# Sample attention spread over the neighbouring projection passes, and the output projection in two passes

**Profile.** How to read it: one execution, slowest core, us unless ns; L and a number is a source line. 1 busy time by engine, 2 the same in 40 slices (tenths; PEclk the granted TensorE clock), 3 DMA queues, 4 the chain that set the end, 5 groups by cost and what they waited for, 6 DMA issues and landing times.

```text
span 3394.7 us, 60578 instructions
## 1 busy us (share of the span) xinstructions
PE 3196.1 (94%) x24426; PEld 3024.6 (89%) x24426; DVE 1904.9 (56%) x2631; ACT 1317.7 (39%) x1920; POOL 201.9 (6%) x238
## 2 busy tenths in 40 slices
PE   7999999998799799998899699999999999999996
PEld 5789999996589799995299589999999999999996
DVE  4544244424766547746212788888888885322224
ACT  5433233325333445433022555555555553321222
POOL 0000000001231000001111000000000001100012
PEclk9999999999799999999899899999999999999998
DMA  7553333332200455767622333433333334432323
GB/s 266 167 182 89 90 90 93 93 82 65 74 2 1 146 161 181 232 210 285 246 94 93 125 109 115 123 118 115 114 121 118 118 118 146 139 106 93 106 93 113
DMA packets 434854, 426.96 MB, mean 126 GB/s; under 512 B 21499, under 2 KB 396556, under 8 KB 426719
## 3 DMA queue, kind: packets, MB, share of 16 engines
q1 hardware_dynamic: 419802, 345.07, 32.9%
q0 software_dynamic: 12352, 69.55, 5.8%
q10 hardware_dynamic: 2576, 10.62, 0.9%
HBM read 391.48 MB, written 33.95 MB: 125 GB/s over the span
## 4 chain that ended last, share of the span: by engine, by line
PE 81%; DVE 8%; issue 4%; DMA 3%; ACT 2%; POOL 2%; ACTq 0%; DVEq 0%; SPq 0%; POOLq 0%
PE ps L2294 21%; PE ps L2716 14%; PE ps L2545 9%; PE ps L2685 8%; PE ps L2687 8%; PE ps L2686 8%; PE ps L2291 4%; PE ps L2640 2%; DMA cache<-in_cache_mem_k 1%; DVE w_low L1489 1%; PE ps L2442 1%; ACT w_high L896 1%; PE ps L2473 1%; DVE cache L1991 1%; PE ps L2346 1%
## 5 line engine op out<-in xcount | busy, mean ns | idle before, releaser
L1489 DVE TENSOR_TENSOR w_low<-w_raw,w_high 128x1024 fp32r<-128x1024 f32 x324 | 396.5, 1225 | 747.9 <-ACT w_high L896 747.7
L2685 PE MATMUL ps<-set_high,w_hi 128*128 128x260 f32 x2464 | 701.6, 285 | 14.9 <-DVE set_low L2106 8.9
L2687 PE MATMUL ps<-set_high,w_lo 128*128 128x260 f32 x2464 | 699.2, 284 | 0.0
L2686 PE MATMUL ps<-set_low,w_hi 128*128 128x260 f32 x2464 | 699.2, 284 | 0.0
L896 ACT ACTIVATE w_high<-w_raw 128x1024 fp32r<-128x1024 f32 x324 | 343.0, 1060 | 712.2 <-PE ps L2294 375.6
L2685 PEld LDWEIGHTS ps<-set_high,w_hi 128*128 128x128 f32 x2464 | 467.1, 190 | 17.5 <-DVE set_low L2106 9.3
L2687 PEld LDWEIGHTS ps<-set_high,w_lo 128*128 128x128 f32 x2464 | 468.0, 190 | 0.0
L2686 PEld LDWEIGHTS ps<-set_low,w_hi 128*128 128x128 f32 x2464 | 466.7, 189 | 1.2 <-issue 1.2
L2294 PE MATMUL ps<-x_high,w_high 128*128 128x260 f32 x2080 | 418.2, 283 | 5.5 <-DVE w_low L1489 4.5
L2294 PE MATMUL ps<-x_low,w_high 128*128 128x260 f32 x2080 | 418.3, 283 | 0.0
L2294 PE MATMUL ps<-x_high,w_low 128*128 128x260 f32 x2080 | 417.4, 282 | 0.0
(11 more groups left out here) (475 smaller groups left out, 5616.9 us busy)
## 6 DMA issues: line engine op xcount, KB each, us to landing
w_raw<-in_w_in SPq DMA_DIRECT2D x96, 512.0 KB
raw<-in_ffn_w_up SPq DMA_DIRECT2D x176, 256.0 KB, 2.9
raw<-in_ffn_w_gate SPq DMA_DIRECT2D x176, 256.0 KB, 3.2
raw<-in_ffn_w_down SPq DMA_DIRECT2D x176, 256.0 KB, 2.9
w_raw<-in_w_out SPq DMA_DIRECT2D x64, 512.0 KB
w_raw<-in_xa_wq SPq DMA_DIRECT2D x64, 512.0 KB
w_raw<-in_xa_wk SPq DMA_DIRECT2D x32, 512.0 KB
w_raw<-in_xa_wv SPq DMA_DIRECT2D x32, 512.0 KB
```

The lines of the kernel that those rows point to most:

```text
L1489: dve.tensor_tensor(w_low[:, slot], w_raw[:, (g.slab0 + jj) % RAW], w_high[:, slot].bitcast(F32), ALU.subtract).then_inc(sem("w_low_ready" ...
L2685: pe.matmul(ps[:, bank, 0:HALF], high, set_high[:, kp, x], start=kp == 0, stop=False)
L2686: pe.matmul(ps[:, bank, 0:HALF], high, set_low[:, kp, x], start=False, stop=False)
L2687: ins = pe.matmul(ps[:, bank, 0:HALF], low, set_high[:, kp, x], start=False, stop=kp == KP - 1)
```

**Starting point.**

| | before |
|---|---|
| time, median of 3 runs | 3403.95 us |
| profiled execution | 3396.29 us |
| its span | 3394.7 us |
| granted TensorE clock, mean | 0.972 |
| TensorE busy | 3196.1 us (94%) |
| VectorE busy | 1904.9 us (56%) |
| ScalarE busy | 1317.7 us (39%) |
| GpSimd busy | 201.9 us (6%) |
| TensorE's share of the chain that ended last | 81% |
| waits on key-tile DMAs in that chain | 1% |
| `L2640`, the samples' value products, in that chain | 2% |

**Task.**

```python
D_MODEL = 2048; SEQ = 512; DEC_BATCH = 8; N_MEM = 256; XA_HEADS = 4; XA_HEAD_DIM = 512

def cross_attn(xn, mk, mv, p):
    B, L, _ = xn.shape
    q = (xn @ p['xa_wq']).reshape(B, L, XA_HEADS, XA_HEAD_DIM)
    s = jnp.einsum('blhd,bmhd->bhlm', q.astype(F32), mk.astype(F32)) * (XA_HEAD_DIM ** -0.5)
    pr = jax.nn.softmax(s, axis=-1)
    o = jnp.einsum('bhlm,bmhd->blhd', pr.astype(mv.dtype), mv).reshape(B, L, XA_WIDTH)
    return o @ p['xa_wo']

def decoder_layer(x, ..., mk, mv, p):
    m, ... = mixer(rmsnorm(x, p['norm_mix_pre']), ...)
    x = x + rmsnorm(m, p['norm_mix_post'])
    c = cross_attn(rmsnorm(x, p['norm_xa_pre']), mk, mv, p)
    x = x + rmsnorm(c, p['norm_xa_post'])
    f = swiglu(rmsnorm(x, p['norm_ffn_pre']), p)
    return x + rmsnorm(f, p['norm_ffn_post']), ...
```

**Change tried.**

- The output projection runs in two passes of 32 slabs, first over tokens 0..255 (`x1_high`, `x1_low`), then over 256..519 with the samples in it. Its weights are streamed and split twice.
- The query transposes go into the two query passes, and the 8 key transposes behind slabs 18 to 25 of the second.
- Keys and values of the samples share one ring of six 1 MB slots. Three key tiles are loaded in the first query pass between the four stores of `x_mid`.
- The first 5 of the 16 key tiles are scored in the second query pass, one head behind each slab from slab 10; the other 11 stay between the prompt's steps.
- The samples' softmax, value products (one tile behind each of the slabs 8 to 23) and turns go into the first output pass.
- The sum of squares of the output projection goes from GpSimd to ScalarE and VectorE, by group; the first group is weighed by its norm in the second pass.

The diff, cut to its core:

```diff

```

More of the change, by code:

```diff
@@ L343, in build @@
         kv_rows = at("kv_rows", [P, MT, D], F32, H1 + NC * M * 4)
+        x1_high, x1_low = (at(n, [P, NC, GN[1]], F32R, group_at[k]) for k, n in enumerate(("x1_high", "x1_low")))
+        x0_high, x0_low = (at(n, [P, NC, GN[0]], F32R, XH + k * NC * GN[0] * 4) for k, n in enumerate(("x0_high", "x0_low")))
+        RING0 = XH + 2 * NC * GN[0] * 4
+        ring = [at(f"ring{k}", [P, D], F32, RING0 + k * D * 4) for k in range(4)]
+        assert XL <= RING0 and RING0 + 4 * D * 4 <= H0
         top[0] = H0
-        cache = more("cache", [P, 3, D])
+        ring += [more(f"ring{k}", [P, D]) for k in (4, 5)]
+        q_wide1 = more("q_wide1", [P, D])
         probs_t = more("probs_t", [P, MT, SEQ])
         probs = more("probs", [P, TT, M])
+        assert top[0] <= H1
+        RN = len(ring)
+        q_wide = [at("q_wide0", [P, D], F32, X_IN), q_wide1]
+        top[0] = X_IN + 4 * TB + (NC + 1) * B * 4
+        stats = more("stats", [P, 3, TT * XH_])
+        s_stats = more("s_stats", [P, 4])
         s_scores = more("s_scores", [P, MT, B * XH_])
         eye_b = more("eye_b", [P, B, B])
[L350 to L360, removed]
+        s_probs = more("s_probs", [P, M])
+        assert top[0] <= nc.sbuf_usable_end and X_IN + D * 4 <= X_IN + 4 * TB
+        spread = at("spread", [P, MT, B, XH_, B], F32, CONV + 3 * TB)
+        qs_rows = at("qs_rows", [P, D], F32, RING0 + 3 * D * 4)
+        os_rows = at("os_rows", [P, D], F32, H0 + 2 * D * 4)
         x_mid = nc.dram_tensor("x_mid", (P, NC * T), F32, kind="Internal").ap()
@@ L547, in piece @@
             return next((c for c in range(NC) if p0 + 4 * c // 3 == p), None)
+        SCORE0 = 10
+        SCORED = 5
+        K_TURN0 = 18
+        VALUE0 = 8
+        WEIGH0 = 6
         O_BANK = g_out[0].acc(1) * 4
@@ L670, in _, with load_keys, load_values, load_query @@
             pool.dma_start(xs_rows2[0:B, :], i["x_sample"][:, 0, :]).then_inc(sem("xs_rows"), 16)
[L672 to L691, removed]
+            def load_keys(t):
+                pool.dma_start(ring[t % RN][:], i["cache_mem_k"][0, t // MT, t % MT * P:(t % MT + 1) * P].rearrange("m h d -> m (h d)")).then_inc(sem(f"ring{t % RN}"), 16)
+            def load_values(k):
+                t = B * MT + k
+                pool.dma_start(ring[t % RN][:], i["cache_mem_v"][0, k // MT, k % MT * P:(k % MT + 1) * P].rearrange("m h d -> m (h d)")).then_inc(sem(f"ring{t % RN}"), 16)
+            def load_query(b):
+                pool.dma_start(q_wide[b % 2][:], q_mid[b:b + 1, :].to_broadcast([P, D])).then_inc(sem(f"q_wide{b % 2}"), 16)
+            pool.wait_ge(sem("slab_used"), g_q[0].slab0)
             for c in range(0, NC, 4):
@@ L712, in _ @@
             pool.wait_ge(sem("q_mid"), 16)
-            for b in range(B):
-                if b >= 2:
-                    pool.wait_ge(sem("s_scored"), (b - 1) * MT)
[L716 to L723, removed]
-                else:
[L725 to L729, removed]
+            pool.wait_ge(sem("new_summed"), 2)
+            load_query(0)
+            pool.wait_ge(sem("x_mid"), 64)
+            pool.wait_ge(sem("norm_low"), 2 * NC)
+            pool.dma_start(kv_rows[:], o["p_mem_k"][0, 0].rearrange("(t p) h d -> p t (h d)", p=P)).then_inc(sem("k_rows"), 16)
+            load_query(1)
+            for t in range(3, RN):
+                load_keys(t)
+            for t in range(RN, 2 * B * MT):
+                k = t - B * MT
+                b = (t - 3) // 2
+                if t % 2 and b < B:
+                    pool.wait_ge(sem("s_scored"), (b - 1) * MT)
+                    load_query(b)
+                if k < 0:
+                    pool.wait_ge(sem("s_scored"), t - RN + 1)
+                    load_keys(t)
+                else:
+                    if k < RN:
+                        pool.wait_ge(sem("s_scored"), t - RN + 1)
+                    else:
+                        pool.wait_ge(*after("s_valued", k - RN + 1))
+                    load_values(k)
             for c in range(FF):
@@ L1227, in _ @@
                     new_high(1, piece(p - 1, 7))
+                if p >= 10 and p % 8 == 2:
+                    query_row(p // 8 - 1)
             for p in range(SLABS):
@@ L1231, in _ @@
                     new_root(1)
[L1232 to L1237, removed]
+                    query_row(3)
+                if K_TURN0 < p <= K_TURN0 + NC // 2:
+                    key_turned(p - K_TURN0 - 1)
             act.dma_start(kv_rows[:], o["p_mem_v"][0, 0].rearrange("(t p) h d -> p t (h d)", p=P)).then_inc(sem("v_rows"), 16)
@@ L1278, in load_x, with take_o, sample_exponentials, sample_rows @@
                               x_mid[:, 2 * kp * T:(2 * kp + 2) * T]).then_inc(sem(f"x_in{kp % 2}"), 16)
[L1280 to L1283, removed]
+            def take_o(k, j):
+                g = O_GROUP[k]
+                b = acc_ready(g_o[k], 0, j)
+                acc = ps[:, b:b + 2, 0:GN[g]]
+                act.wait_ge(sem("post_added"), (2 + k) * DB + j)
+                act.activation(post_sq[:, :, 0:GN[g]], acc, ACT.Square).then_inc(sem("post_squared"), 1)
+                act.activation(xa_out[:, 2 * j:2 * j + 2, GROUP[g]], acc, ACT.Copy).then_inc(sem("acc_taken"), 1)
+            def sample_exponentials():
+                act.wait_ge(*after("s_max", 1))
+                act.activation(s_probs[0:B * XH_], ps[0:B * XH_, 2, 0:M], ACT.Exp, bias=s_stats[0:B * XH_, 1:2], scale=SCALE,
+                               accum_out=s_stats[0:B * XH_, 2:3]).then_inc(sem("s_exp"), 1)
+            def sample_rows():
+                act.wait_ge(*after("s_valued", B * MT))
+                act.wait_ge(sem("s_scored"), B * MT)
+                for k in range(2):
+                    ins = act.activation(os_rows[0:B, k * 2 * 512:(k + 1) * 2 * 512].rearrange("p (h d) -> p h d", h=2), ps[0:B, 2 + 4 * k:4 + 4 * k, :], ACT.Copy)
+                ins.then_inc(sem("os_rows"), 1)
+            def sample_high():
+                act.wait_ge(*after("os_turned", 1))
+                act.activation(x0_high[:, :, SEQ // 2:GN[0]], ps[:, 2, 0:NC * B].rearrange("p (c b) -> p c b", b=B), ACT.Copy).then_inc(sem("s_o_high"), 1)
             def first_high(n):
@@ L1295, in first_high @@
                 act.activation(w_hi[k][:, 6:14], w_sums[n % 2][:].rearrange("p s a c -> p (s a) c"), ACT.Copy).then_inc(sem("w_high"), 1)
[L1297 to L1307, removed]
+            for p in range(SLABS):
+                split_high(g_o[0], 0, p + SPLIT)
+                if p == 3:
+                    sample_exponentials()
+                if p == VALUE0 + B * MT:
+                    sample_rows()
+                if p == VALUE0 + B * MT + 2:
+                    sample_high()
+                if p % SL == SL - 1:
+                    take_o(0, p // SL)
+            for p in range(SLABS):
+                if p + SPLIT < SLABS:
+                    split_high(g_o[1], 0, p + SPLIT)
+                else:
+                    first_high(p + SPLIT - SLABS)
+                if p == 3:
+                    post_root(2)
+                if p == 8:
+                    act.wait_ge(sem("x_mid"), 64)
+                    act.wait_ge(sem("s_scored"), B * MT)
+                    load_x(0)
+                    load_x(1)
+                if p % SL == SL - 1:
+                    take_o(1, p // SL)
             def high_of_raw(n, k):
@@ L1917, in scale_q, with sample_score @@
                 dve.tensor_tensor(q_t[g][:, 2 * j:2 * j + 2], ps[:, b:b + 2, 0:GN[g]], r, ALU.mult).then_inc(sem("acc_taken"), 1)
+            def sample_score(k, h):
+                b, c = k // MT, k % MT
+                if h == 0:
+                    dve.wait_ge(sem(f"ring{k % RN}"), 16 * (k // RN + 1))
+                    dve.wait_ge(sem(f"q_wide{b % 2}"), 16 * (b // 2 + 1))
+                hd = D // XH_
+                tile = ring[k % RN][:, h * hd:(h + 1) * hd]
+                ins = dve.tensor_tensor_reduce(tile, tile, q_wide[b % 2][:, h * hd:(h + 1) * hd], 1.0, 0.0, ALU.mult, ALU.add,
+                                               s_scores[:, c, b * XH_ + h:b * XH_ + h + 1])
+                if h == XH_ - 1:
+                    ins.then_inc(sem("s_scored"), 1)
             for p in range(SLABS):
@@ L1963, in _ @@
                     scale_q(1, p // SL)
-            def two(t):
-                return t.rearrange("p (h t) -> p h t", h=2)
+                if SCORE0 <= p < SCORE0 + SCORED * XH_:
+                    sample_score((p - SCORE0) // XH_, (p - SCORE0) % XH_)
             def row_max(h, t):
@@ L2001, in _ @@
             normalize(0, TT - 1)
-            for k in range(EARLY):
-                sample_scores(k)
             for h in range(XH_):
@@ L2016, in _ @@
             R = B * XH_
-            dve.wait_ge(*after("s_turned", 1))
-            link(dve.tensor_reduce(s_stats[0:R, 0:1], ps[0:R, 0, 0:M], AX_X, ALU.max))
```

(155 more changed lines are left out.)

108 lines of the change are left out of this document (46 added, 62 removed).

**Forecast.** TensorE was the limit, except between query and output projections, where VectorE waits for key tiles. Gains together 28 us, against costs of 5 and 2 us, net 21 to 24 us off: 3380 us, range 3362 to 3397 us.

**Effect.** Run time stayed within half a per cent, down by 0.25%.

The changed kernel takes 3392.4 us (median of 10 runs, 3386.1 to 3397.14) against 3402.18 us (10 runs, 3395.94 to 3407.8) for the kernel before on the same chip: a ratio of 0.9975, 95% interval 0.9964 to 0.9986. It is faster by about 0.25%, or 8 to 10 us, and not by the 21 to 24 us that were forecast; the time lies near the upper end of the stated range.

The account below looks back on a forecast made before the run.

Parts of the forecast that it names:

- The phase between the query passes and the output projection: From 1541 to 1639 us: five tiles taken out and a deep ring shrink it about 17 us, transposes' gain included.
- the hand-overs around the samples' value products: Between the value products, the phase before and the output projection: about 6 us of hand-overs fall to about 1 us.
- What bounds the attention stage: Between the projections, VectorE waits for key tiles; afterwards about 60 us of VectorE work against about 62 us of TensorE's.
- Late weight slabs: In the query passes, added key and query loads delay weight slabs: a cost of 5 us.
- The second output pass: In the output projection, the second pass's start and extra small steps cost 2 us.
- The norm behind the last pass: At the end, half the norm's weighing and half the 3.41 us reciprocal are already done: about 6 us gained.
- The way to a slower kernel that the prediction named: GpSimd's traffic slows weights; TensorE waits some 8 us more in all four passes, ending about 3408 us; slower: chance 0.08.

**Why the prediction missed.**

The prediction had a gain of 21 to 24 us: three gains of 17, 5 and 6 us less two costs of 5 and 2 us. The measured gain is some 9 us, and the traces size each term. They are single executions, so a microsecond or so of each stage is variation. The phase with its hand-overs came out 6.3 us under its forecast, the norm 4.2 us and the second output pass 2.7 us; less 0.9 us that the late slabs cost under theirs, that is the whole of the 12 us between 21 and 9 us.

- **The phase between the query passes and the output projection, and the hand-overs around the samples' value products: forecast 17 and 5 us less, measured 15.7 us for the two. This is the step that failed most.** The 15.7 us are made of three parts. The transposes' own stretch fell from 11.7 to 3.1 us, and 4.4 us of it came back behind the slabs of the query passes. The attention stage fell by only 6.0 us, from 84.8 to 78.8 us. And 5.5 us of hand-overs went: with the value products put back in one piece ahead of the two output passes the stage from the attention's end on took 255.8 us, woven in 250.3 us. But these hand-overs stand ahead of the first value product, at 1634 to 1639 us, and the prediction's phase ran to 1639 us, so they were already in it. Within its own bounds the phase came out near the forecast, 15.5 us net of the transposes, and for the further 5 us nothing was left: the 4.1 us between the last value product and the output projection did go, but a slab and a value tile in turn take 6.59 us where they take 6.43 us apart, and the small transposes now stand in the passes too.
- **What bounds the attention stage.** The prediction saw VectorE and its waits for key tiles as the limit there, and the trace of the kernel before bears that out. It put what was left for VectorE at about 60 us, though five tiles of 2.8 us out of 65.8 us leave 52 us; the trace has 51.1 us. What it did not name are the hand-overs between TensorE, ScalarE and VectorE that remain when VectorE has room: in the changed kernel TensorE is busy 65.4 us in the stage, as before, and waits 13.5 us. With no tile scored early the stage took 83.0 us, 4.1 us more, though the five tiles are 12.2 us of work for VectorE. With the score instructions cut to 16 of 512 channels, 171 in place of 686 ns, it still took 72.5 us.
- **Late weight slabs: forecast 5 us, measured 4.1 us, and 2.6 to 4.7 us in three other traces with the same loads. This step was about right.** The cause is a burst of 7 MB on GpSimd's queue near slab 2 of the second query pass. With the same loads spread over the pass, the query passes took 199.9 us in place of 206.2 us, and 2.3 us more than the 197.6 us before.
- **The second output pass: forecast 2 us with its small steps, measured 4.7 us.** Two passes with the value products in one piece took 255.8 us where one pass took 251.1 us. The number of matmuls is the same, 1536, but those of 256 and 264 columns start 120 and 122 to 122.5 ns apart where those of 260 start 119.0 ns apart, and one more sum stands in the passes. The one pass, as it is written, takes all eight banks of PSUM, so there was no weaving without the second pass, and the two nearly cancel: the stage from the attention's end on gained 0.8 us.
- **The norm behind the last pass: forecast 6 us, measured 1.8 us to the program's last matmul.** The work did shrink as forecast: weighing a chunk takes VectorE 487 ns in place of 754 ns, 4.3 us over 16 chunks, and the reciprocal 1.81 us in place of 3.41 us. But the last sum now waits 2.2 us for the squares that ScalarE makes of the last block, where before it ran on from the last slab, and so it ended 5.0 us after the last slab and not 2.7 us. Of the rest, 1.8 us are seen at the last matmul (1502.2 against 1504.0 us behind the last slab); four other traces with the same code there took 1501.5 to 1505.4 us, so this term is known to within some 3 us only.

The chain of waits of the changed kernel shows that end (start, us, what):

```profile
1888.81 0.60 ACT post_sq L1290
1889.41 0.04 issue
1889.46 1.90 PE ps L2761 x4
...
1892.30 1.81 DVE ssum L1898
```

and that of the kernel before:

```profile
1885.29 2.73 PE ps L2657 x12
```

The main cause of the measured outcome: TensorE bounds these stages and nothing was taken from its work. The change took about 20 us out of three places (8.7 us between the passes and the attention, 6.0 us in the attention, 5.5 us ahead of the value products), and 13 us of that were handed back, 8.6 us in the query passes (4.4 us of transposes that moved there, 4.1 us of late weight slabs) and 4.7 us by the second output pass. The way to a slower kernel that the prediction named, some 8 us more of waiting for weights in each of four passes, came to 3.4 us more in one pass (8.7 against 5.3 us) and did not occur in the three others. That the time still lies inside the stated range, at its upper end, is owed to the range's width and not to the terms.

**What to carry to other kernels.**

Where work of a second engine is moved out of a stage, the stage can shrink only by the idle time of the engine with the most work in it, and only where that idle time waits for what was moved: read the waits by what ended them, not the second engine's busy time. When a sum has one term for a phase and one for the waits beside it, write down where the phase ends, or the same wait is counted twice. Loads that are issued early should be issued one by one, each behind a step of the stream they share the DMA engines with; here a burst of long rows on one queue starved a stream of short rows on another. Splitting a pass to have something to weave into has a price of its own, which is best measured with the woven work put back in one piece.

**What the runs showed of the hardware.**

Matmuls on float32r data that start back to back with a 128x128 weight block each were 119.0 ns apart for 260 columns, in one pass where two neighbours use the same block, and 120 ns apart for 256 columns, in a pass where each has its own (118 ns in the second pass of the mixer's output projection); 264 columns took 122 to 122.5 ns. So 256 columns in place of 260 bought no time here. Whether the repeated block is the reason was not tried.

While GpSimd's queue held 7 MB of loads in packets of 7.4 KB, the weights' queue with packets of 1 KB moved about as many packets and so got 76 of 406 GB/s over 22 us; with 4 MB of such loads in the same 22 us it got 179 of 363 GB/s.
